# Sample attention between the feature steps of the output projection

## The diff under test

TensorE's order changes, and ScalarE's with it. `new_scores` and `new_products` now do one head for each call. Group 1 of r = 0 has one sliding-window score head behind each of its eight feature steps, group 2 one forgetting score head behind each. Group 4 has the transposes of units 0 and 1 behind its first and fifth step. Group 5 has a sliding-window product head behind each step, with the transposes of units 2 and 3 behind the fifth and the eighth, and group 6 a forgetting product head behind each. ScalarE's exponentials, copies and high parts move to the matching places.

```diff
--- before.py
+++ after.py
@@ -907,16 +907,20 @@
                 for r in range(2):
                     for q in range(12):
                         b, j, c = (q // 2) % 2, q % 2, q // 4
+                        if r == 0 and q == 4:
+                            pt_evac(0)
+                            pt_evac(1)
+                        if r == 0 and q == 5:
+                            pt_evac(2)
                         act.wait_ge(sm("y_mm"), l * 24 + r * 12 + q + 1)
                         copy(y[:, r * 4 + b * 2 + j, c * CH:(c + 1) * CH], ps[:, q % (4 if r else 2), 0:CH]).then_inc(sm("y_ev"), 1)
-                        if r == 0 and q < 2:
-                            expo(2 * q)
-                            expo(2 * q + 1)
-                        if r == 0 and q in (2, 3):
-                            pt_evac(2 * q - 4)
-                            pt_evac(2 * q - 3)
-                        if r == 0 and q == 4:
+                        if r == 0 and q in (1, 2):
+                            expo(2 * q - 2)
+                            expo(2 * q - 1)
+                        if r == 0 and q == 5:
+                            pt_evac(3)
                             o_hi(0)
+                        if r == 0 and q == 6:
                             o_hi(1)
                         if r == 0 and q == 9:
                             split_hi(l, W_WO0 + 2)
@@ -1843,26 +1847,26 @@
                 pe.matmul(ps[0:NH_F, 5, 2 * P:2 * P + NEW], logf[NEWP:P, TT, :], tri[NEWP:P, NEWP:P], start=False, stop=False, skip_group_check=True)
                 pe.matmul(ps[0:NH_F, 5, 2 * P:2 * P + NEW], lcs[:, 1, :], onesd[:, 0:NEW], start=False, stop=True,
                           skip_group_check=True).then_inc(sm("ck_tr"), 1)
-                def new_scores(w):
-                    if w == 0:
+                def new_scores(w, hd):
+                    if w == 0 and hd == 0:
                         pe.wait_ge(sm("zero_ok"), 1)
                         pe.wait_ge(sm("ck_ev"), l + 1)
                         pe.wait_ge(sm("aq_ok"), 2 * (l + 1))
                     W = WIN + NEW if w < 2 else PAST + NEW
-                    for hd in range(4):
...
                         pe.matmul(out, qn, kft[r, h // 2, :], start=True, stop=False)
 
                         pe.matmul(out, ident[0:NH_F, h:h + 1].broadcast_to([NH_F, NEW]), fsn[:, :], start=False, stop=False)
                         pe.matmul(out, fs[:, PAST:], ident[0:NH_F, h:h + 1].broadcast_to([NH_F, W]), start=False, stop=False)
                         ins = pe.matmul(out[:, PAST:W], identb[0:NEW, 0:NEW], causb[0:NEW, 0:NEW], start=False, stop=True)
-                    ins.then_inc(sm("a_mm"), 1)
+                    if hd == 3:
+                        ins.then_inc(sm("a_mm"), 1)
 
                 def new_transposes(w):
                     pe.wait_ge(sm("a_norm"), l * 4 + w + 1)
@@ -1873,21 +1877,21 @@
                         ins = pe.transpose(ps[:, TB[w % 2], kb * P:(kb + 1) * P], ap[w][:, c0:c0 + P], ident[:, :])
                     ins.then_inc(sm("at_mm"), 1)
 
-                def new_products(w):
+                def new_products(w, hd):
                     pe.wait_ge(sm("at_ev"), l * 4 + w + 1)
...
+                    if hd == 3:
+                        ins.then_inc(sm("ao_mm"), 1)
 
                 def step(n, out, b, j, cs, k, nk, m_hi, m_lo):
                     whv, wlv = w_view(wh[slot(l, n)], n), w_view(wl[slot(l, n)], n)
@@ -1912,22 +1916,18 @@
                             pe.wait_ge(sm("y_ev"), l * 24 + r * 12 + (q - 3 if r and q >= 2 else q - 1))
                         for k in range(KT):
                             ins = step(W_WO0 + b, ps[:, q % (4 if r else 2), 0:CH], b, j, slice(c * CH, (c + 1) * CH), k, KT, hh, hl)
-                        ins.then_inc(sm("y_mm"), 1)
+                            if k == KT - 1:
+                                ins.then_inc(sm("y_mm"), 1)
+                            if r == 0 and q in (1, 2):
+                                new_scores(2 * q - 2 + k // 4, k % 4)
+                            if r == 0 and q == 4 and k in (0, 4):
+                                new_transposes(k // 4)
+                            if r == 0 and q in (5, 6):
+                                new_products(2 * q - 10 + k // 4, k % 4)
+                            if r == 0 and q == 5 and k in (4, 7):
+                                new_transposes(2 + k // 6)
                         if q in (9, 11):
                             free_slots(7)
-                        if r == 0 and q == 0:
-                            for w in range(4):
-                                new_scores(w)
-                        if r == 0 and q == 2:
-                            new_transposes(0)
-                            new_transposes(1)
-                        if r == 0 and q == 3:
-                            for w in range(2):
-                                new_products(w)
-                                new_transposes(w + 2)
-                        if r == 0 and q == 4:
-                            new_products(2)
-                            new_products(3)
                         if r == 1 and q == 4:
                             mean(l, NPOST1, 0)
                         if r == 1 and q == 7:
```

More of the change, by code:

```diff
@@ L1851, in new_scores @@
                     W = WIN + NEW if w < 2 else PAST + NEW
-                    for hd in range(4):
[L1853 to L1859, removed]
+                    h = 4 * (w % 2) + hd
+                    r = slice(64 * (h % 2), 64 * (h % 2) + 64)
+                    out = ps[32 * hd:32 * hd + 32, AB[w], 0:W]
+                    qn = aqs[r, (0 if w < 2 else 4) + h // 2, :]
+                    if w < 2:
+                        ins = pe.matmul(out, qn, kst[r, w, :], start=True, stop=True)
+                    else:
                         pe.matmul(out, qn, kft[r, h // 2, :], start=True, stop=False)
@@ L1874, in new_transposes @@
                     ins.then_inc(sm("at_mm"), 1)
-                def new_products(w):
+                def new_products(w, hd):
                     pe.wait_ge(sm("at_ev"), l * 4 + w + 1)
                     pt = apt[w % 2]
[L1879 to L1890, removed]
+                    h = 4 * (w % 2) + hd
+                    out = ps[64 * (h % 2):64 * (h % 2) + 64, OB[w // 2], (h // 2) * NEW:(h // 2 + 1) * NEW]
+                    pc = slice(hd * NEW, (hd + 1) * NEW)
+                    if w < 2:
+                        pe.matmul(out, cvs[:, 64 * w:64 * w + 64], pt[:, 0, pc], start=True, stop=False)
+                        ins = pe.matmul(out, vs_new[NEWP:P, 64 * w:64 * w + 64], pt[NEWP:P, 1, pc], start=False, stop=True)
+                    else:
+                        for kb in range(2):
+                            pe.matmul(out, cvf[:, kb, h * HD:(h + 1) * HD], pt[:, kb, pc], start=(kb == 0), stop=False)
+                        ins = pe.matmul(out, vf[NEWP:P, TT, h * HD:(h + 1) * HD], pt[NEWP:P, 2, pc], start=False, stop=True)
+                    if hd == 3:
+                        ins.then_inc(sm("ao_mm"), 1)
                 def step(n, out, b, j, cs, k, nk, m_hi, m_lo):
```

## What the kernel has to compute

```
def swa_sample(q, kk, vv, sinks):                 # 8 query heads, 2 key heads, 128 cached + 32 new keys
    s = jnp.einsum('bqhgd,bkhd->bhgqk', qg, kk).astype(jnp.float32) * SCALE
    p = sink_softmax(s, sink)
    o = jnp.einsum('bhgqk,bkhd->bqhgd', p.astype(vv.dtype), vv)
...
def fox_sample(q, kk, vv, lf):                    # 8 heads, 256 cached + 32 new keys
    s = jnp.einsum('bqhd,bkhd->bhqk', q, kk).astype(jnp.float32) * SCALE
    s = s + F[:, :, P:, None] - F[:, :, None, :]
    s = jnp.where(mask, s, -jnp.inf)
    p = jax.nn.softmax(s, axis=-1)
    o = jnp.einsum('bhqk,bkhd->bqhd', p.astype(vv.dtype), vv)
...
    o = jnp.concatenate([swa_sample(...), fox_sample(...)], axis=-1)
    xs = xs + gt1 * rms_norm(jnp.dot(o, w_out[l]), g_post_mix[l])
```

## Where the time went without the edit

| What | us |
|---|---|
| median of 3 runs | 3145.56 (3139.29 to 3149.74) |
| the profiled execution | 3134.87 |
| its span, first to last instruction | 3133.1 |
| TensorE matmuls busy | 2945.0 (94%) |
| VectorE busy | 1318.4 (42%) |
| ScalarE busy | 965.0 (31%) |

### One profiled run, no edit

One profiled execution on the slowest core, in us unless ns is written; L12 is line 12 of the kernel. 1 busy time (PEld: TensorE's weight loads), 2 busy tenths in 40 slices (PEclk: granted clock), 3 DMA queues, 4 the chain that ended last, 5 costly groups with the idle time before them and its releaser, 6 DMA issues. The chain is left out here.

```text
span 3133.1 us, 48148 instructions
## 1 busy us (share of the span) xinstructions
PE 2945.0 (94%) x19659; PEld 2744.0 (88%) x19675; DVE 1318.4 (42%) x2391; ACT 965.0 (31%) x1944; POOL 85.6 (3%) x79
## 2 busy tenths in 40 slices
PE   6998868899999999999999988788999999999997
PEld 5998657779999999999989966677789999999997
DVE  3124747722633333333451356477045333333334
ACT  4222536633411122211341144366143221111222
POOL 0000011100000000000000000211000000000000
PEclk8999779989999999999999978799899999999999
DMA  8111220013221111111221013101212111111121
GB/s 283 41 56 58 93 97 2 17 55 115 78 68 54 54 67 54 40 67 54 107 78 54 33 56 135 55 2 47 79 64 74 54 40 54 40 45 48 40 82 56
DMA packets 135345, 203.33 MB, mean 65 GB/s; under 512 B 8352, under 2 KB 90320, under 8 KB 134672
## 3 DMA queue, kind: packets, MB, share of 16 engines
q1 hardware_dynamic: 135200, 201.27, 18.7%
HBM read 170.45 MB, written 31.00 MB: 64 GB/s over the span
## 5 line engine op out<-in xcount | busy, mean ns | idle before, releaser
L1520 PE MATMUL ps<-hh,wh 128*128 128x352 f32 x2304 | 758.8, 329 | 14.9 <-DVE wl L1043 11.0
L1522 PE MATMUL ps<-hh,wl 128*128 128x352 f32 x2304 | 746.6, 324 | 0.0
L1521 PE MATMUL ps<-hl,wh 128*128 128x352 f32 x2304 | 745.1, 323 | 0.0
L1520 PE MATMUL ps<-uh,wh 128*128 128x352 f32 x1536 | 500.2, 326 | 4.1 <-DVE modn L1470 2.6
L1521 PE MATMUL ps<-ul,wh 128*128 128x352 f32 x1536 | 493.0, 321 | 0.0
L1522 PE MATMUL ps<-uh,wl 128*128 128x352 f32 x1536 | 492.9, 321 | 0.0
L1520 PEld LDWEIGHTS ps<-hh,wh 128*128 128x128 f32 x2304 | 437.6, 190 | 21.2 <-DVE wl L1043 11.0
L1521 PEld LDWEIGHTS ps<-hl,wh 128*128 128x128 f32 x2304 | 438.8, 190 | 1.3
L1522 PEld LDWEIGHTS ps<-hh,wl 128*128 128x128 f32 x2304 | 437.6, 190 | 0.0
L566 ACT ACTIVATE wh<-raw 128x2048 fp32r<-128x2048 f32 (+1 forms) x90 | 172.0, 1911 | 581.9 <-PE ps L1899 580.9
L1043 DVE TENSOR_TENSOR wl<-raw,wh 128x2048 fp32r<-128x2048 f32 (+1 forms) x90 | 207.6, 2307 | 324.2 <-ACT wh L566 324.2
(11 more groups left out here) (250 smaller groups left out, 3909.4 us busy)
## 6 DMA issues: line engine op xcount, KB each, us to landing
ada_v<-w_ada SPq DMA_DIRECT2D x32, 1024.0 KB, 7.1
raw<-w_up SPq DMA_DIRECT2D x32, 1024.0 KB, 5.1
raw<-w_down SPq DMA_DIRECT2D x32, 1024.0 KB, 5.0
raw<-w_in SPq DMA_DIRECT2D x16, 1024.0 KB, 5.5
x_kept<-xr SPq DMA_DIRECT2D x6, 1408.0 KB, 9.4
xf<-x_kept SPq DMA_DIRECT2D x2, 4224.0 KB, 12.6
x_kept<-xf SPq DMA_DIRECT2D x6, 1408.0 KB, 5.5
xr<-x_kept SPq DMA_DIRECT2D x2, 4224.0 KB, 13.0
```

Source lines behind the costliest of these rows:

```text
L1520: pe.matmul(out, w_hi, m_hi, start=start and k == 0, stop=False)
L1521: pe.matmul(out, w_hi, m_lo, start=False, stop=False)
L1522: return pe.matmul(out, w_lo, m_hi, start=False, stop=stop and k == nk - 1)
```

## Expected

The prediction took TensorE, busy 94% of the span, as the bound. Scores +7.1 and products -0.2 us a layer made +13.8 us for two layers, added to 3145.56: 3159 us, range 3134 to 3166.

## Timing with the edit

New time over old: 1.0048, so close to no change.

The changed kernel takes 3153.26 us (median of 13 runs, 3143.03 to 3165.61), the kernel before 3134.93 us (median of 13 runs, 3132.52 to 3149.74): a ratio of 1.0048, with a 95% interval of 1.0032 to 1.0064. It is slower by half a per cent, 18.3 us by the medians. The median of before is 10.6 us lower here than that of the three runs shown ahead of the prediction.

The account below looks back on a forecast made before the run.

Parts of the forecast that it names:

- The clock in group 2: Forgetting scores in group 2: three heads at the upper clock, five at the lower, 24.8 us a layer; chance 0.62.
- The slow start of group 3: Group 3 after the scores starts at the lower clock and pays the same 2.4 us as before.
- Lone sliding-window heads: Group 1: eight heads, each alone at 0.28 us plus 0.18 of joints, 3.7 us a layer.
- The joint back: Change from narrow to wide work on TensorE: 0.09 us at the upper clock, bounds 0 and 0.17.
- Products: Transposes and products, groups 4 to 6: 12.8 us for 13.0, clock at 1.00, slow tails gone, -0.2 us a layer.
- No new wait: Rival: TensorE waits before transposes or products, +8 us, 3167; chance 0.03. The forecast counted no such wait.
- The sum: Scores +7.1 us and products -0.2 us: +6.9 us a layer, +13.8 us for two layers.
- The time: Whole kernel: median of three runs, 3145.56 us, plus 13.8 gives 3159.4, rounded 3159.
- The reason given: Group 2 loses the clock through forgetting scores' 64 and 8 rows, not tile width; one wide step is too little.
- The first rival: Clock holds at 1.00 through group 2: -5.3 us a layer, -10.6 in all, 3135 us; chance 0.20.
- Waiting gaps: Skill page blames TensorE's waits for clock loss; by it neither order loses the clock, the first rival's figure, 3135 us.

Follow-up runs that it names:

- products_only: Against the kernel before: transposes and products spread over groups 4 to 6 as in the change, scores left in their block behind group 0; ratio 0.9976.
- rows128_before: Against the kernel before: same order, the two 8-row matmuls of each forgetting score head made 128 rows high with zeros; ratio 0.9944.
- rows128_one: Against the kernel before: same order, only one of the two 8-row matmuls of a forgetting score head (fsn) given 128 rows; ratio 0.9941.
- two_steps: Against the changed kernel: sliding-window scores in one block behind group 0, a forgetting score head behind every second feature step; ratio to before 1.0048.
- three_steps: Against the changed kernel: sliding-window scores in one block behind group 0, a forgetting score head behind every third feature step; ratio to before 0.9949.

## Looking back

### Why the prediction was right, point by point

**The clock in group 2** decided the sign, as predicted, though not the larger part of the loss. It fell in both layers, where three heads at the upper clock had been assumed: about 2.5 were there in the first layer (the third head's L1866 is the first slow one, 1.06 us for 0.65), and two in the second, where group 2 starts at 2225.3 and the clock is 0.50 from 2230.1. Group 2 cost 25.5 and 27.0 us over a plain group where the sum had 24.8. Beside its feature step a head took 3.87 us at the lower clock for 3.84, and 1.90 at the upper for 1.88.

**The slow start of group 3** was 2.2 us in both layers for 2.4.

**Lone sliding-window heads** were mis-sized: 4.6 us in place of 3.7. The price of a turn was taken as the half of two turns that followed each other, 0.28 us; alone, a head keeps the next wide matmul away for 0.38 us. The joint back, taken as 0.09 with bounds of 0 and 0.17, measured 0.11.

**Products** cost 12.4 us of added time where the sum had 12.8 and before had 12.9, and kept 1.00 throughout. The slow tails went, the joints took their place. products_only shows it alone.

**No new wait** came: the changed kernel's matmuls are busy in all of every window shown, and there is no idle time in front of those of L1877, L1887 or L1891. (Only the weight loads pause there, 3.5 us in sum over 16 of them at each of the last two lines, waiting for no engine.)

**The sum.** +6.9 us a layer was predicted, +9.5 and +9.3 were measured; the first layer's figure has 1.6 us of a slow start of group 0. The clock fell there at 659.95, just behind 1.61 us of idle time that ends at group 0's first matmul, ahead of all that the change moves. All 24 ways have this gap, and seven of them start slow. Without it the two layers gave 17.3 us for 13.8: the lone heads are 1.7 us of the difference, the earlier fall 2.9, and smaller terms, the products above all, take about 1 us back.

**The time.** That 3159 lies within 6 us of 3153.26 is in part luck. It was worked out from a before of 3145.56 us, 10.6 more than the median of its 13 runs, and an addition 4.5 us less than the 18.3 measured; the two misses point opposite ways. From 3134.93 the same sum would have given 3149.

**The reason given** was right in its kind and weak in one place. That the 8-row matmuls and not the 32 columns cost the clock was read from the earlier trace rows, which could not tell it: that stretch lasts 3.6 us, and the score block itself kept 1.00 for 5.3 us. rows128_before showed it. Nor does few rows explain the product blocks that the prediction put beside it, as the product head shown at rows128_one says. How much wide work is needed beside them could not be read, and the judgement that one step in a round would not do was a guess between neighbours that came out. two_steps shows that even twice as much would not have done, three_steps that three times as much does. The first rival, a gain of 10.6 us, has its mechanism in three_steps, which gains 15 us on the two ways, with the sliding-window heads kept in their block.

**Waiting gaps.** The Trainium skill, "TensorE: Matmul & The Clock Gate", section "HAM oscillation — how this bites in real kernels", puts the loss of the clock down to gaps in which TensorE waits, and by that both orders would have kept 1.00 here. The trace disagrees four times over (two kernels, two layers): TensorE was busy 15.50 of 15.50 and 14.70 of 14.70 us before, 23.10 of 23.10 and 25.00 of 25.00 in the changed kernel.

### What to carry to other kernels

A TensorE that is busy all the time can still fall to half its clock, in this kernel when a long stretch of its work used few rows of the array, and in the product blocks for a cause that is open; look at the granted clock of each stretch, not at busy time. Such work was cheapest made taller with rows that multiply zeros, which cost 0.08 us a head here. Otherwise it can be spaced so far that the clock is seen to hold; a spacing that does not reach that point was worse than the block, because it pays for joints and draws wide matmuls into the slow stretch. Small tiles that run side by side in different column strips should stay side by side: eight heads added 0.8 us together, joints included, and 4.6 us one at a time. And ask what the old order loses too: though the clock falls in plain sight in the new order, more than half of the loss was the plain price of joints and lone heads.

### What the runs showed of the hardware that was not expected

A head whose three long matmuls have 64, 8 and 8 rows loses the clock in its block, and one with 64, 128 and 8 rows keeps it (rows128_one), with the same columns. The cost of the height is small: a head with 64, 128 and 128 rows took 1.78 us at the upper clock for 1.70 of one with 64, 8 and 8. The change from clock lost to clock kept between two and three feature steps for each head is worth 17 us a layer (17.0, and 15.5 with a slow group 0), with nothing in between seen. And the code around an edit does not keep its time: between profiles, the parts that no experiment touched differ by up to 25 us (2984.8 to 3009.5), more than most effects measured here, and the difference goes with how long they stood at the lower clock (221.9 to 281.4 us); without the way as a second yardstick, products_only would have been read as a gain of 7.5 us.
